# Where the expert weights wait: unit places shifted by half a slot, and one expert sent ahead in the mixer

## The chip, the cores and the metric

The kernel runs on one core of one Trainium2 chip, as one launch. The metric is device time in microseconds (us), the median of several executions. All data are float32 in device memory, and the weights of one layer's experts (96 MiB) do not fit on the chip, so they are streamed in while the layer is computed.

## The reference

A two-layer model over 272 tokens (16 meta tokens, 256 of the sequence) of width 1024. Layer 0 mixes the tokens with an RWKV-7 recurrence beside a gated linear recurrence; layer 1 mixes them with gated linear attention. After each mixer comes a hierarchical mixture of 32 experts: a router picks one of four groups and two experts in it for each token, and each expert computes `silu(h @ w_gate) * (h @ w_up)` and then `@ w_down`. Cut to what matters here:

```python
for layer in range(2):
    h = h + mixer(rms_norm(h, norm))                     # e_w_out / o_w_out is its last product
    hf = rms_norm(h, m_norm[layer])
    for e in range(32):                                  # w_gate, w_up: 1024 x 256; w_down: 256 x 1024
        hid = silu(hf @ w_gate[e]) * (hf @ w_up[e])
        y = y + (hid @ w_down[e]) * combine[:, e:e + 1]  # zero where the token did not choose e
    h = h + y
return rms_norm(h[:, 16:], final_norm)
```

One of an expert's three matrices is 1 MiB.

## The kernel before

**Units and slots.** The 32 experts are worked in eight groups of four. Each group has three units: 3q holds the gate matrices of its four experts, 3q + 1 the up matrices, 3q + 2 the down matrices. So a layer has 24 units of 4 MiB. Four slots of 4 MiB in the tile `M` hold them (`slots`), in the order of `UNIT_SLOT`. Within a slot each expert has 2048 elements per partition, and `0:D` and `D:2 * D` are its two halves. For gate and up the halves are the first and the last four of the eight steps k of the inner dimension; for down they are its two steps k. Beside the slots, some places that are free at the start of the stage take half an expert each, 0.5 MiB: `aside`, which lies in K0, K1, a piece of `M` and `yst[1]`. A first half of an up matrix of unit 4 is kept in each.

**Who sets the order.** SP (SyncE) issues all weight transfers in program order, in `experts(y)` for y = 0, 1. Each wait stands in that same order: a transfer whose place is not free yet holds all those behind it. The place of unit u becomes free when the unit that had the slot before it, `UNIT_PREV[y][u]`, has been multiplied; TensorE then raises `unit_done`. `half_done` is raised after the first half (k below 4) of units 0 and 1. `res_done` counts the parts of the mixer's output product, `oc_set`, `mix_part` and `mixE` other steps of the mixers: these let the first units in while the mixer's last buffers are still in use. In unit 3 a few pieces are split so that each goes out as soon as a part of the output weights has been used.

On TensorE, `loaded(u)` waits for a unit's transfers, `half_gu` multiplies half units of gate or up (L1531) and the loop at L1603 multiplies the down units. Between them TensorE gathers the next group's tokens (L1476), turns back and combines the last group's results (L1484, L1491, L1493). After group 3 there is an overflow pass for experts that more than 32 tokens chose; its three matrices are loaded into a slot after unit 8 is done, and unit 15 follows it. The last down unit of a layer is sent in four pieces by columns (L433).

**Between the layers.** After the first layer's last unit SP sends the second mixer's input weights (`o_w_in`, in 13 pieces through a ring of five places, which lies over slot 0 and part of slot 1) and its output weights (`wout`, two column halves, which lie over slot 3). With piece 8 goes `fnb`, the final norm's gain copied to all partitions, 0.5 MiB, into `H[:, 2, :]`. Then `experts(1)` begins: unit 0 when `mix_part` is 1, units 1 and 2 and three asides when it is 4, unit 3 in two halves at `res_done` 9 and 11, the fourth aside behind it, unit 4 at `half_done` 3, unit 5 in two halves at `half_done` 4 and after unit 1, and from unit 6 on each after its `UNIT_PREV`.

In the first layer unit 1's last expert, first half, goes to `yst[0]` (so that slot place is free for a half of unit 5), unit 3 goes in three pieces, and units 4 and 5 are sent in pieces after `half_done` 1, unit 0, `half_done` 2 and unit 1. From unit 6 on it is as in the second layer.

The general wait is this one:

```python
elif u > 5:
    sp.wait_ge(s("unit_done"), NU * y + UNIT_PREV[y][u] + 1)
```

with `UNIT_PREV` of unit 8 being unit 4, and of unit 9 unit 5, in both layers.

Of the kernel before, what the change touches and what calls it, by code (L numbers as in the profile page):

```python
# [13 lines left out]
P = 128  # L14
# [46 lines left out]
FIRST_LAYER = [UNIT_SLOT[0][:NU - 1].count(j) for j in range(4)]  # L61
OV_SLOT = [1, 0]
# [26 lines left out]
def program(nc, a, out, y_dram):  # L89
    ctx = ExitStack()  # L90
    with ctx:
# [110 lines left out]
        wout = M[:, 37120:45312].rearrange("p (h k d) -> p h k d", h=2, k=KD)  # L202
# [81 lines left out]
        fnb = H[:, 2, :]  # L284
# [7 lines left out]
        def _(sp):  # L292
# [49 lines left out]
            def experts(y):  # L342
# [23 lines left out]
                for u in range(NU):  # L366
# [13 lines left out]
                    if u == 0:  # L380
                        if y == 0:
                            sp.wait_ge(s("oc_set"), NC)
                        else:
                            sp.wait_ge(s("mix_part"), 1)
                    elif u == 1 and y == 1:
                        sp.wait_ge(s("mix_part"), 4)
                    elif u == 3:
                        sp.wait_ge(s("res_done"), (4, 9)[y])
                        sp.dma_start(slots[j][:, 0:2, :], gate[:, 4:6, :]).then_inc(s(f"ld_s{j}"), 16)
                        if y == 0:  # L390
                            sp.wait_ge(s("res_done"), 5)
                            sp.dma_start(slots[j][:, 2, :], gate[:, 6, :]).then_inc(s("ld_wout"), 16)
                            sp.wait_ge(s("res_done"), 6)
                            sp.dma_start(yst[0], up[:, 3, 0:D]).then_inc(s("ld_pv_ys"), 16)
                            sp.dma_start(slots[j][:, 3, :], gate[:, 7, :]).then_inc(s(f"ld_s{j}"), 16)
                            continue
                        sp.wait_ge(s("res_done"), 11)
# [5 lines left out]
                    elif u == 4:  # L403
                        set_aside(2 + y)
                        if y == 0:
                            sp.dma_start(slots[UNIT_SLOT[y][5]][:, 3, 0:D], down[:, 7, 0:D]).then_inc(s("ld_lruw_e5"), 16)
# [21 lines left out]
                    for h in range(1 if u == 3 else 0, 2):  # L428
# [12 lines left out]
                        elif u == 4:  # L441
                            sp.dma_start(slots[j][:, 2 * h:2 * h + 2, 0:D], src[:, 4 + 2 * h:6 + 2 * h, D:2 * D]) \
                                .then_inc(s(f"ld_s{j}"), 16)
                        elif u == 5:
                            if h == 1:
                                sp.wait_ge(s("unit_done"), NU * y + UNIT_PREV[y][u] + 1)
                            sp.dma_start(slots[j][:, :, D * h:D * h + D], src[:, 4:8, D * h:D * h + D]).then_inc(s(f"ld_s{j}"), 16)
# [25 lines left out]
            for g, (c0, w) in enumerate(O_GROUPS):  # L473
# [15 lines left out]
                if g == 8:  # L489
                    sp.dma_start(fnb, a["final_norm"].rearrange("(o d) -> o d", o=1).broadcast_to([P, D])).then_inc(s("ld_wr"), 16)  # L490
# [513 lines left out]
        def _(pe):  # L1004
# [361 lines left out]
            def part(y, n, c0, w, bank, ks=range(8)):  # L1366

                for k in ks:
                    res = ps[:, BANK[y][bank], 0:w]
                    if y:  # L1370
                        w_out = wout[:, c0 // 512, k, c0 % 512:c0 % 512 + w]
                    else:
                        w_out = woutE[:, c0 // 256:(c0 + w) // 256, k, :]
# [83 lines left out]
            def experts(y):  # L1457
# [49 lines left out]
                def loaded(u):  # L1507
                    j = UNIT_SLOT[y][u]
                    pe.wait_ge(s(f"ld_s{j}"), 32 * (FIRST_LAYER[j] * y + UNIT_TURN[y][u] + 1))
                    if y == 0 and u == 1:  # L1510
                        pe.wait_ge(s("ld_pv_ys"), 272)
                    elif y == 0 and u == 3:
                        pe.wait_ge(s("ld_wout"), 80)
                    elif y == 0 and u == 5:
                        pe.wait_ge(s("ld_lruw_e5"), 96)

                def half_gu(u, q, x, ks=range(KD)):
                    if u == 4:
                        pe.wait_ge(s("ld_half"), 64 + 80 * y)
                    for k in ks:  # L1520
                        if x == 0 and k % (4 if q else 2) == 0:
                            pe.wait_ge(s("xg_set"), gathers(y, q, k))
                        for e in range(4):
# [3 lines left out]
                            elif u == 4 and k >= KD // 2 and (e < 3 or y == 1):  # L1527
                                w = gu_w[UNIT_SLOT[y][u]][:, e, k - KD // 2, :]
                            elif u == 1 and y == 0 and k < KD // 2 and e == 3:
# [22 lines left out]
                for q in range(NQ):  # L1552
# [13 lines left out]
                    else:  # L1566
                        if q == NQ - 1:
# [3 lines left out]
                            pe.wait_ge(s("ld_half"), 160)  # L1571
# [27 lines left out]
                    for hf in range(2):  # L1599
                        for k in range(2):  # L1600
                            for e in range(4):
                                r = slice(32 * e, 32 * e + 32)
                                ins = pe.matmul(ps[r, 4 + hf, :], hidT[:, k, r],  # L1603
# [1146 lines left out]
```

## Time and profile before

| | |
|---|---|
| time, median of 3 runs | 788.54 us (788.47 to 789.06) |
| the profiled execution's own time | 786.11 us |
| its span in the profile | 784.2 us |
| TensorE matmuls busy | 715.6 us (91%) |
| weight loads of TensorE busy | 457.2 us (58%) |
| VectorE, ScalarE, GpSimd busy | 324.4, 205.7, 32.1 us |
| read from device memory | 240.00 MB, 307 GB/s over the span |
| chain that ended last | PE 55%, DMA 17%, DVE 4%, issue 2%, SP's queue 2% |

In the profile PE is TensorE, PEld its weight loads, DVE VectorE, ACT ScalarE, POOL GpSimd, SP SyncE; an engine's name with a q is its sequencer, so SPq rows are transfers being issued. L449 is line 449 of the kernel. Times within the profile are counted from the start of the span. The first layer's expert stage runs from about 195 to 412 us, the second mixer to about 571, and the second layer's expert stage from there to the end. A row of a transfer gives the time of its issue; the line "DMA to landing" gives, for the issues of the row above it, how long after the issue the last of the data was reported, least, median and most. Where two transfers are issued back to back the most belongs to the second.

### The profile page before, as it was taken

How to read it: one execution, taken by the hardware profiler on the slowest of the kernel's cores; microseconds unless marked ns; L12 is line 12 of the kernel's file. 1: busy time of each engine (PE TensorE's matmuls, PEld its weight loads, DVE VectorE, ACT ScalarE, POOL GpSimd, SP SyncE). 2: the span in 40 equal slices, each digit the busy share in tenths (PEclk: the TensorE clock that was granted, in tenths of full speed). 3: DMA queues.
4: the chain of work that ended last, by engine and by line, in shares of the span. 5: the costliest groups of instructions: out<-in, count | busy, mean ns of one | idle time of the engine just before them, and what ended most of it. 6: DMA issues, size and time to landing. Idle time of an engine off the chain costs nothing.

```text
span 784.2 us, 16721 instructions
## 1 busy us (share of the span) xinstructions
PE 715.6 (91%) x7436; PEld 457.2 (58%) x7436; DVE 324.4 (41%) x688; ACT 205.7 (26%) x414; POOL 32.1 (4%) x99
## 2 busy tenths in 40 slices
PE   8999999999989999899999999999998977786795
PEld 6777787658645564445537746785764533333442
DVE  7476977535353322332246064542445321221222
ACT  2574577215100000000032354530510000000003
POOL 7006000000000000000000000000000000000000
PEclk9999999999999998899999999999999998988999
DMA  8654113499999999999999722009999999999995
GB/s 265 198 104 144 55 56 111 180 422 365 341 424 420 421 419 421 410 421 420 414 353 371 247 85 78 1 16 418 417 386 422 420 421 420 420 421 421 420 407 197
DMA packets 72069, 242.14 MB, mean 309 GB/s; under 512 B 9846, under 2 KB 37612, under 8 KB 51260
## 3 DMA queue, kind: packets, MB, share of 16 engines
q1 hardware_dynamic: 71788, 240.52, 78.5%
q8 instruction: 59, 0.97, 0.5%
q10 hardware_dynamic: 208, 0.54, 0.2%
q14 instruction: 14, 0.11, 0.0%
HBM read 240.00 MB, written 1.05 MB: 307 GB/s over the span
## 4 chain that ended last, share of the span: by engine, by line
PE 55%; DMA 17%; DVE 4%; issue 2%; SPq 2%; PEld 0%; ACT 0%; PEldq 0%; ACTq 0%
PE ps L1531 10%; PE ps L1852 10%; PE ps L1375 7%; DMA M<-in_m_w_gate_dram 6%; DMA M<-in_m_w_down_dram 6%; PE ps L1476 6%; DMA M<-in_m_w_up_dram 4%; PE ps L1491 4%; PE ps L1603 4%; DVE H L2466 1%; PE ps L1390 1%; SPq L433 1%; PE ps L1746 1%; SPq L449 1%; PE ps L1014 1%
## 5 line engine op out<-in xcount | busy, mean ns | idle before, releaser
L1531 PE MATMUL ps<-M 128*32 128x256 f32 x2016 | 124.5, 396 | 18.4 <-DMA M<-in_m_w_gate_dram 10.8
L1531 PEld LDWEIGHTS ps<-M 128*32 128x32 f32 x2016 | 66.5, 114 | 74.7 <-issue 17.5
L1068 PE MATMUL ps<-M 128*128 128x272 f32 x352 | 85.3, 397 | 1.0 <-DVE M L1981 1.0
L1852 PE MATMUL ps<-M 128*128 128x256 f32 (+2 forms) x288 | 79.9, 434 | 0.0
L1476 PEld LDWEIGHTS ps<-M 128*128 128x128 f32 x608 | 71.5, 192 | 12.2 <-issue 11.7
L1476 PE MATMUL ps<-M 128*128 128x128 f32 x608 | 76.9, 278 | 0.0
L1068 PEld LDWEIGHTS ps<-M 128*128 128x128 f32 x352 | 65.6, 190 | 16.3 <-issue 1.7
L1491 PE MATMUL ps<-M 128*128 128x512 f32 (+1 forms) x120 | 62.6, 646 | 7.3 <-DVE H L2466 5.3
L1603 PE MATMUL ps<-M 128*32 128x512 f32 x448 | 55.8, 643 | 13.3 <-DMA M<-in_m_w_down_dram 13.3
L1852 PEld LDWEIGHTS ps<-M 128*128 128x128 f32 x288 | 53.7, 190 | 22.6 <-issue 15.6
L2463 DVE TENSOR_TENSOR H<-H,ps 128x512 f32<-128x512 f32 x60 | 41.2, 687 | 58.6 <-PE ps L1491 58.3
L1375 PE MATMUL ps<-M 128*128 128x512 f32 (+1 forms) x160 | 57.5, 512 | 0.0
L2442 DVE TENSOR_TENSOR M<-ps,gm 128x512 f32<-128x512 f32 x28 | 19.4, 692 | 64.2 <-PE ps L1476 64.2
L1491 PEld LDWEIGHTS ps<-M 128*128 128x128 f32 (+1 forms) x120 | 19.9, 194 | 42.9 <-DVE H L2463 18.1
L812 ACT ACTIVATE M<-ps 128x272 f32<-128x272 f32 x16 | 6.4, 398 | 143.7 <-PE ps L1484 143.7
L1375 PEld LDWEIGHTS ps<-M 128*128 128x128 f32 x160 | 29.6, 190 | 23.0 <-issue 21.5
L810 ACT ACTIVATE M<-ps 128x256 f32<-128x256 f32 x16 | 6.1, 384 | 132.5 <-PE ps L1531 132.5
L1603 PEld LDWEIGHTS ps<-M 128*32 128x32 f32 x448 | 14.9, 117 | 43.5 <-issue 42.3
L2518 DVE COPY M<-ps 128x512 f32<-128x512 f32 x14 | 9.7, 692 | 59.1 <-PE ps L1603 59.1
L2466 DVE TENSOR_TENSOR H<-H,ps 16x256 f32<-16x256 f32 x32 | 13.3, 414 | 31.6 <-PE ps L1493 31.3
L2513 DVE TENSOR_TENSOR M<-M,ps 128x256 f32<-128x256 f32 x16 | 6.7, 420 | 43.5 <-PE ps L1531 43.5
L818 ACT ACTIVATE M<-ps 128x512 f32<-128x512 f32 x16 | 9.6, 597 | 57.6 <-PE ps L1603 54.6
(462 smaller groups left out, 834.3 us busy)
## 6 DMA issues: line engine op xcount, KB each, us to landing
M<-in_m_w_gate_dram SPq DMA_DIRECT2D x31, 2048.0 KB, 18.5
M<-in_m_w_down_dram SPq DMA_DIRECT2D x26, 2048.0 KB, 21.3
M<-in_m_w_up_dram SPq DMA_DIRECT2D x25, 2048.0 KB, 20.7
M<-in_o_w_in_dram SPq DMA_DIRECT2D x12, 1024.0 KB, 9.1
M<-in_e_w_in_dram SPq DMA_DIRECT2D x11, 1024.0 KB, 6.1
M<-in_m_w_down_dram SPq DMA_DIRECT2D x9, 1024.0 KB, 18.6
M<-in_m_w_up_dram SPq DMA_DIRECT2D x8, 1024.0 KB, 17.5
M<-in_e_w_out_dram SPq DMA_DIRECT2D x4, 1024.0 KB, 5.3
```

The costliest lines, as they stand in the source:

```text
L818: nc.scalar.activation(yst[q % 2][:, 0:512], ps[:, 4, :], ACT.Copy).then_inc(s("ya"), 1)
L1068: ins = pe.matmul(ps[:, n % 4, 0:T], wringE[:, (n // 2) % 4, k, (n % 2) * P:(n % 2) * P + P], (xnE if n else xuE)[:, k], start=(k == 0), s ...
L1375: ins = pe.matmul(res, mixT[:, k, TOK[n]], w_out, start=(k == 0), stop=(k == 7))
L1476: ins = pe.matmul(ps[:, 1 + k // 4, (k % 4) * P:(k % 4) * P + P], xn[:, n, k, :], R[:, n, :], start=(n == 0), stop=(n == nt - 1))
L1491: return pe.matmul(ps[:, bank, :], rt_[:, TOK[n]], ys[:, 512 * hf:512 * hf + 512], start=True, stop=True)
L1531: ins = pe.matmul(ps[32 * e:32 * e + 32, 3 * x, 0:FF], xgT[q % 2][:, k, 32 * e:32 * e + 32], w, start=(k == 0), stop=(k == KD - 1))
L1603: ins = pe.matmul(ps[r, 4 + hf, :], hidT[:, k, r], dn_w[UNIT_SLOT[y][u]][:, e, k, 512 * hf:512 * hf + 512], start=(k == 0), stop=(k == 1))
L1852: ins = pe.matmul(ps[rows, unit % 4, 0:n], lhs(k), rhs(k), start=(k == 0), stop=(k == KD - 1))
L2442: return tt(xgT[q % 2][:, 4 * b:4 * b + 4], ps[:, 1 + b, :].rearrange("p (k t) -> p k t", k=4), gm[:, y, 4 * b:4 * b + 4].unsqueeze(2).to_ ...
L2463: return tt(H[:, n, c], H[:, n, c], ps[:, 6 + j % 2, :], ALU.add)
L2466: ins = tt(H[0:META, 2, c], H[0:META, 2, c], ps[32 * g:32 * g + META, 6 + j % 2, 0:256], ALU.add)
L2518: v.tensor_copy(yst[q % 2][:, 512:1024], ps[:, 5, :]).then_inc(s("yd"), 1)
```

## The change

Eight things are edited; the arithmetic stays as it was.

- **Units 5 and 6, both layers.** The first halves (k = 0) of three of unit 5's down matrices go to unit 4's slot (`D:2 * D`, which unit 4 leaves free), sent when unit 0 is done; their second halves go where the first halves stood in unit 5's slot, sent at `half_done` 2 (4 in the second layer). The first halves of three of unit 6's gate matrices go to unit 5's slot, sent when unit 1 is done, and the rest of unit 6 when unit 2 is done.
- **Units 8 and 9.** As units 4's and 5's slots now also hold parts of units 5 and 6, unit 8 waits for unit 5 and unit 9 for unit 6 (`AFTER`).
- **Second layer, unit 1.** It is sent without the first half of its fourth matrix, which goes to `yst[0]` later, as in the first layer. A half of unit 5's fourth matrix takes the place left free.
- **Second layer, unit 3.** Three pieces at `res_done` 9, 10 and 11, as in the first layer.
- **Output weights.** The second column half is sent as two quarters that lie one behind the other (`woutO`), so that a quarter's place is free when its part is done.
- **Sent in the mixer.** Gate matrix 3 of the second layer's unit 0 goes out right after the last piece of `o_w_in`, and half of unit 4's fourth matrix goes to `H[:, 2, :]` with piece 8.
- **The final norm's gain** is therefore sent into K0, just ahead of unit 8 of the second layer.
- **TensorE** reads the moved halves from their new places, and its waits count the moved transfers.

The diff, cut to its core:

```diff
+MOVED = 3
+AFTER = {8: 5, 9: 6}
...
-        wout = M[:, 37120:45312].rearrange("p (h k d) -> p h k d", h=2, k=KD)
+        wout = M[:, 37120:41216].rearrange("p (k d) -> p k d", k=KD)
+        woutO = M[:, 41216:45312].rearrange("p (g k d) -> p g k d", g=2, k=KD)
...
-        fnb = H[:, 2, :]
+        fnb = K0[:, 0:D]
...
                             sp.wait_ge(s("mix_part"), 1)
+                            sp.dma_start(slots[j][:, 0:3, :], gate[:, 0:3, :]).then_inc(s(f"ld_s{j}"), 16)
+                            continue
                     elif u == 1 and y == 1:
                         sp.wait_ge(s("mix_part"), 4)
+                        but_quarter(u, up[:, 0:4], "ld_pv_ys")
+                        continue
...
-                        if y == 0:
-                            sp.wait_ge(s("res_done"), 5)
...
-                        sp.wait_ge(s("res_done"), 11)
+                        sp.wait_ge(s("res_done"), (5, 10)[y])
+                        sp.dma_start(slots[j][:, 2, :], gate[:, 6, :]).then_inc(s("ld_wout"), 16)
+                        sp.wait_ge(s("res_done"), (6, 11)[y])
+                        sp.dma_start(yst[0], up[:, 3, 0:D]).then_inc(s("ld_pv_ys"), 16)
+                        sp.dma_start(slots[j][:, 3, :], gate[:, 7, :]).then_inc(s(f"ld_s{j}"), 16)
+                        continue
...
-                    elif u == 5 and y == 1:
-                        sp.wait_ge(s("half_done"), 4)
-                    elif u > 5:
-                        sp.wait_ge(s("unit_done"), NU * y + UNIT_PREV[y][u] + 1)
+                    elif u > 6:
+                        sp.wait_ge(s("unit_done"), NU * y + AFTER.get(u, UNIT_PREV[y][u]) + 1)
                     src = (gate, up, down)[kind]
-                    if y == 0 and u == 5:
-                        sp.wait_ge(s("half_done"), 2)
-                        sp.dma_start(slots[j][:, 0:3, 0:D], down[:, 4:7, 0:D]).then_inc(s(f"ld_s{j}"), 16)
-                        sp.wait_ge(s("unit_done"), UNIT_PREV[y][u] + 1)
-                        sp.dma_start(slots[j][:, 0:3, D:2 * D], down[:, 4:7, D:2 * D]).then_inc(s(f"ld_s{j}"), 16)
-                        sp.dma_start(slots[j][:, 3, D:2 * D], down[:, 7, D:2 * D]).then_inc(s("ld_lruw_e5"), 16)
+                    if u == 8 and y == 1:
+                        sp.dma_start(fnb, a["final_norm"].rearrange("(o d) -> o d", o=1).broadcast_to([P, D])).then_inc(s("ld_wr"), 16)
+                    m = MOVED
+                    if u == 5:
+                        sp.wait_ge(s("unit_done"), NU * y + 1)
+                        sp.dma_start(slots[UNIT_SLOT[y][4]][:, 0:m, D:2 * D], down[:, 4:4 + m, 0:D]).then_inc(s("ld_lruw_e5"), 16)
+                        sp.wait_ge(s("half_done"), 2 * y + 2)
+                        sp.dma_start(slots[j][:, 0:3, 0:D], down[:, 4:7, D:2 * D]).then_inc(s(f"ld_s{j}"), 16)
+                        sp.wait_ge(s("unit_done"), NU * y + 2)
+                        sp.dma_start(slots[j][:, 3, D:2 * D], down[:, 7, D:2 * D]).then_inc(s(f"ld_s{j}"), 16)
                         continue
+                    if u == 6:
+                        sp.wait_ge(s("unit_done"), NU * y + 2)
+                        sp.dma_start(slots[UNIT_SLOT[y][5]][:, 0:m, D:2 * D], gate[:, 8:8 + m, 0:D]).then_inc(s("ld_pv_ys"), 16)
+                        sp.wait_ge(s("unit_done"), NU * y + 3)
+                        sp.dma_start(slots[j][:, 0:3, D:2 * D], gate[:, 8:11, D:2 * D]).then_inc(s(f"ld_s{j}"), 16)
+                        sp.dma_start(slots[j][:, 3, :], gate[:, 11, :]).then_inc(s(f"ld_s{j}"), 16)
+                        continue
...
-                    for h in range(2):
-                        sp.dma_start(wout[:, h], a["o_w_out"][0].rearrange("(k p) d -> p k d", p=P)[:, :, 512 * h:512 * h + 512]) \
-                            .then_inc(s("ld_wout"), 16)
+                    w_out = a["o_w_out"][0].rearrange("(k p) d -> p k d", p=P)
+                    sp.dma_start(wout, w_out[:, :, 0:512]).then_inc(s("ld_wout"), 16)
+                    for x in range(2):
+                        sp.dma_start(woutO[:, x], w_out[:, :, 512 + 256 * x:768 + 256 * x]).then_inc(s("ld_wout"), 16)
...
                 if g == 8:
-                    sp.dma_start(fnb, a["final_norm"].rearrange("(o d) -> o d", o=1).broadcast_to([P, D])).then_inc(s("ld_wr"), 16)
+                    sp.dma_start(H[:, 2, :], a["m_w_up"][1].rearrange("e (p k) f -> p e (k f)", k=KD)[:, 7, D:2 * D]).then_inc(s("ld_half"), 16)
+            sp.dma_start(slots[0][:, 3, :], a["m_w_gate"][1].rearrange("e (p k) f -> p e (k f)", k=KD)[:, 3]).then_inc(s("ld_s0"), 16)
             experts(1)
...
+                                w = dn_w[UNIT_SLOT[y][u]][:, e, k, 512 * hf:512 * hf + 512]
+                                if u == 5 and e < MOVED:
+                                    w = dn_w[UNIT_SLOT[y][5 - (k == 0)]][:, e, 1 - k, 512 * hf:512 * hf + 512]
```

## Rows read from the trace of the kernel before

**Rows 1.** TensorE's waits, 185 to 566 us: total us, times, longest (first line).

```profile
PE ps L1491 <- DVE H L2466: 5.3, 7, 0.8
...
```

**Rows 2.** TensorE's waits, 565 to 784 us, first line.

```profile
PE ps L1603 <- DMA M<-in_m_w_down_dram: 13.3, 4, 3.3
...
```

**Rows 3.** TensorE in order of time: start, length, instructions, idle before and its releaser.

```profile
632.80 3.66 PE L1531 MATMUL ps<-M 128*32 128x256 f32 x64 [2.38 <-DMA M<-in_m_w_gate_dram]
```

**Rows 4.** Windows: PE, PEld, DVE, ACT, POOL busy us; clock, DMA share, GB/s.

```profile
235.00:240.00 5.00, 5.00 (x48) 3.29 (x44) 0.72 (x2) 0.60 (x1) 0.00 (x0) 1.00 1.01 416
...
570.00:575.00 5.00, 4.77 (x64) 3.37 (x67) 2.83 (x12) 1.69 (x3) 0.00 (x0) 1.00 0.94 350
...
610.00:615.00 5.00, 4.64 (x70) 2.62 (x70) 0.69 (x1) 0.39 (x1) 0.00 (x0) 1.00 1.01 421
```

**Rows 5.** SP in order of time: issue of unit 9, first layer.

```profile
237.86 0.88 SPq L449 DMA_DIRECT2D M<-in_m_w_gate_dram  x2
```

**Rows 6.** SP in order of time: issue of unit 9, second layer.

```profile
608.60 0.88 SPq L449 DMA_DIRECT2D M<-in_m_w_gate_dram  x2
```

**Rows 7.** Line L449, first layer: issue (ns, time) and landing of units 7, 8, 11.

```profile
L449 SPq DMA_DIRECT2D M<-in_m_w_up_dram x1: 1067/1067/1067, 219.4 to 219.4; - x1
DMA to landing us min/median/max: 17.5/17.5/17.5
...
L449 SPq DMA_DIRECT2D M<-in_m_w_down_dram x2: 368/418/467, 228.0 to 228.4; - x2
...
DMA to landing us min/median/max: 13.9/16.1/18.4
...
L449 SPq DMA_DIRECT2D M<-in_m_w_down_dram x2: 368/420/472, 253.1 to 253.5; - x2
...
DMA to landing us min/median/max: 18.6/20.9/23.2
```

**Rows 8.** Line L449, second layer: unit 0 into an empty queue.

```profile
L449 SPq DMA_DIRECT2D M<-in_m_w_gate_dram x2: 368/420/471, 527.3 to 527.7; - x2
...
DMA to landing us min/median/max: 7.9/10.9/13.9
```

**Rows 9.** Line L449, first layer: units 15 and 21.

```profile
L449 SPq DMA_DIRECT2D M<-in_m_w_gate_dram x2: 368/419/470, 304.6 to 305.1; - x2
...
DMA to landing us min/median/max: 14.2/16.5/18.7
...
L449 SPq DMA_DIRECT2D M<-in_m_w_gate_dram x2: 368/420/471, 367.6 to 368.0; - x2
...
DMA to landing us min/median/max: 12.4/14.7/17.0
```

**Rows 10.** Line L433, first layer: first half of the last down unit.

```profile
L433 SPq DMA_DIRECT2D M<-in_m_w_down_dram x2: 3524/4183/4842, 378.4 to 382.0; - x2
...
DMA to landing us min/median/max: 18.6/19.0/19.5
```

**Rows 11.** TensorE in order of time: units 11 and 23 (first half), first layer.

```profile
280.67 3.64 PE L1603 MATMUL ps<-M 128*32 128x512 f32 x32
...
401.62 1.92 PE L1671 MATMUL ps<-M 128*32 128x512 f32 x16 [0.47 <-ACT M L814]
```

**Rows 12.** Line L449, second layer: units 7 and 8.

```profile
L449 SPq DMA_DIRECT2D M<-in_m_w_up_dram x2: 368/420/472, 592.3 to 592.7; - x2
...
DMA to landing us min/median/max: 15.7/17.9/20.2
...
L449 SPq DMA_DIRECT2D M<-in_m_w_down_dram x2: 368/420/472, 600.1 to 600.5; - x2
...
DMA to landing us min/median/max: 17.8/20.1/22.4
```

**Rows 13.** Line L484: issues of the output weights.

```profile
L484 SPq DMA_DIRECT2D M<-in_o_w_out_dram x2: 2877/2891/2905, 410.4 to 413.4; - x2
```

**Rows 14.** TensorE in order of time: first product with the output weights.

```profile
530.65 1.98 PE L1375 MATMUL ps<-M 128*128 128x512 f32 x4
```

More of the change, by code:

```diff
@@ L404, in experts @@
                         set_aside(2 + y)
-                        if y == 0:
-                            sp.dma_start(slots[UNIT_SLOT[y][5]][:, 3, 0:D], down[:, 7, 0:D]).then_inc(s("ld_lruw_e5"), 16)
+                        sp.dma_start(slots[UNIT_SLOT[y][5]][:, 3, 0:D], down[:, 7, 0:D]).then_inc(s("ld_lruw_e5"), 16)
                         if y == 0:
@@ L429, in experts @@
+                    for h in range(2):
                         if u == NU - 1:
@@ L441, in experts @@
                         elif u == 4:
[L442 to L447, printed above, removed]
+                            es = slice(2 * h, 2 * h + 2 - h)
+                            sp.dma_start(slots[j][:, es, 0:D], src[:, 4 + es.start:4 + es.stop, D:2 * D]).then_inc(s(f"ld_s{j}"), 16)
                         else:
@@ L1369, in part @@
                     res = ps[:, BANK[y][bank], 0:w]
-                    if y:
-                        w_out = wout[:, c0 // 512, k, c0 % 512:c0 % 512 + w]
+                    if y and c0 == 0:
+                        w_out = wout[:, k, :]
                     else:
-                        w_out = woutE[:, c0 // 256:(c0 + w) // 256, k, :]
+                        w_out = woutO[:, c0 // 256 - 2:(c0 + w) // 256 - 2, k, :] if y else woutE[:, c0 // 256:(c0 + w) // 256, k, :]
                         res = res.rearrange("p (g d) -> p g d", d=256)
@@ L1509, in loaded @@
                     pe.wait_ge(s(f"ld_s{j}"), 32 * (FIRST_LAYER[j] * y + UNIT_TURN[y][u] + 1))
[L1510 to L1515, printed above, removed]
+                    if u == 1:
+                        pe.wait_ge(s("ld_pv_ys"), 272 + 48 * y)
+                    elif u == 3:
+                        pe.wait_ge(s("ld_wout"), (80, 144)[y])
+                    elif u == 5:
+                        pe.wait_ge(s("ld_lruw_e5"), 96 + 32 * y)
+                    elif u == 6:
+                        pe.wait_ge(s("ld_pv_ys"), 288 + 48 * y)
                 def half_gu(u, q, x, ks=range(KD)):
                     if u == 4:
-                        pe.wait_ge(s("ld_half"), 64 + 80 * y)
+                        pe.wait_ge(s("ld_half"), 64 + 96 * y)
                     for k in ks:
@@ L1526, in half_gu @@
                                 w = aside[y][e][:, FF * k:FF * k + FF]
-                            elif u == 4 and k >= KD // 2 and (e < 3 or y == 1):
+                            elif u == 4 and k >= KD // 2 and e < 3:
                                 w = gu_w[UNIT_SLOT[y][u]][:, e, k - KD // 2, :]
-                            elif u == 1 and y == 0 and k < KD // 2 and e == 3:
+                            elif u == 4 and k >= KD // 2 and y == 1:
+                                w = H[:, 2, FF * (k - KD // 2):FF * (k - KD // 2) + FF]
+                            elif u == 6 and k < KD // 2 and e < MOVED:
+                                w = gu_w[UNIT_SLOT[y][5]][:, e, k + KD // 2, :]
+                            elif u == 1 and k < KD // 2 and e == 3:
                                 w = yst[0][:, FF * k:FF * k + FF]
@@ L1602, in experts @@
                                 r = slice(32 * e, 32 * e + 32)
-                                ins = pe.matmul(ps[r, 4 + hf, :], hidT[:, k, r],
-                                                dn_w[UNIT_SLOT[y][u]][:, e, k, 512 * hf:512 * hf + 512], start=(k == 0), stop=(k == 1))
+                                w = dn_w[UNIT_SLOT[y][u]][:, e, k, 512 * hf:512 * hf + 512]
+                                if u == 5 and e < MOVED:
+                                    w = dn_w[UNIT_SLOT[y][5 - (k == 0)]][:, e, 1 - k, 512 * hf:512 * hf + 512]
+                                ins = pe.matmul(ps[r, 4 + hf, :], hidT[:, k, r], w, start=(k == 0), stop=(k == 1))
                         ins.then_inc(s("dn_done"), 1)
```

10 lines of the change are left out of this document (2 added, 8 removed).

## The prediction

> **What bounds the kernel now.** I read four views in this order. First the page: TensorE is busy for 715.6 us of 784.2, but the DMA row of the 40 slices also stands at its ceiling through both expert stages, so the page alone does not say which of the two sets the pace. Second, TensorE's waits, and they separate the layers. From 185 to 566 us, which holds the first layer's expert stage and the second layer's mixer, sixteen kinds of wait are listed, the longest 5.3 us in all, and none of them names a DMA [rows 1]. From 565 us on its first lines all name weights, the largest 13.3 us in four waits for a down unit [rows 2]. So the first layer is paced by TensorE and VectorE with the weights ahead of them, and the second layer by the weight stream, from unit 9's wait of 2.38 us at 632.8 on, the first on a DMA [rows 3]. Third, the windows: the stream moves 416 to 421 GB/s where it runs, and falls to 350 only in the 5 us around 573 [rows 4]. Fourth, issue and landing of single units: they tell how far ahead a unit lies.
>
> What the reader should take from this: a microsecond gained by the stream in the first layer is worth nothing unless it was late there; one lost is worth nothing until the lead is used up; in the second layer each counts in full. A unit is 4 MiB, 4.19 MB, and takes 10.0 us at 421 GB/s; I call the time by which a unit lands later than before its lag.
>
> **What the change does to the stream.** Counting the code's issues in MiB, up to the moment unit 3 is done both kernels have sent 32 in either layer: units 0 to 7. Unit 7 is sent when unit 3 is done in both. The kernel before sends unit 8 when unit 4 is done (228.0 us in the first layer, 600.1 in the second) and unit 9 when unit 5 is done. The changed kernel keeps part of unit 5 in unit 4's place and part of unit 6 in unit 5's, so unit 8 must wait until unit 5 is done and unit 9 until unit 6 is. On SP's queue everything behind that wait is held too. What is bought is that 1.5 MiB of unit 5 and 1.5 MiB of unit 6 go out a step earlier. That is the step I look at: unit 5 is finished only at 237.9 us in the first layer [rows 5] and 608.6 in the second [rows 6], by a TensorE and VectorE chain that waits for no DMA, so no earlier weight moves it.
>
> **First layer: a hole of about 5 us.** Unit 7's second transfer is issued at 219.4 us and lands 17.5 later, at 236.9; unit 8's second at 228.4 and lands 18.4 later, at 246.8 [rows 7]. Between them lie 9.9 us, the pace of a full queue. In the changed kernel nothing stands behind unit 7 until 237.9, one us after the last of its data has landed. Lower bound of the lag: unit 8 moves at the full pace from its issue on, 237.9 + 10.0 = 247.9, lag 1.1. Upper bound: a cold start as at 527.3, where the second transfer of 4 MiB lands at 527.7 + 13.9 = 541.6, which is 14.3 after the first issue [rows 8]; 237.9 + 14.3 = 252.2, lag 5.4. The cold start is the nearer row, since here too the queue is empty when the issue comes; I take 5.0.
>
> The trace shows the stream giving back some of this. Unit 15 lands at 305.1 + 18.7 = 323.8, unit 21 at 368.0 + 17.0 = 385.0 [rows 9]: 61.2 us for six units that need 59.8 at 421 GB/s. The 1.4 us lost there are small holes that a late stream fills. So the lag at the layer's end is 5.0 - 1.4 = 3.6. The first half of the last down unit lands at 382.0 + 18.6 = 400.6 [rows 10] and TensorE starts on it at 401.6 [rows 11]: a lead of 1.0. Unit 11, the last before the overflow pass, lands at 253.5 + 23.2 = 276.7 [rows 7] and is used at 280.7 [rows 11]: lead 4.0, a slip of 1.0 that the wait at the end contains, as the slip of the layer is the largest of these and not their sum. Slip: 3.6 - 1.0 = 2.6 us; by the bounds 0 (1.1 is less than the 1.4 given back) and 4.4 (5.4 with nothing given back). The earlier parts of units 5 and 6 bring nothing here, as TensorE did not wait for them.
>
> The slip passes through the mixer unchanged, for that is TensorE's own chain.
>
> **Second layer: a lead gained and lost.** Gate expert 3 (1 MiB) and half an expert of unit 4 (0.5 MiB, into H) now leave during the mixer, when the stream is idle: 1.5 MiB, 3.7 us of stream. The final norm's row (0.5 MiB, 1.2 us) moves the other way, from the mixer to just ahead of unit 8. Net 1 MiB, 2.5 us, if the queue never runs dry. It does, by the same wait. Unit 7 lands at 592.7 + 20.2 = 612.9 before [rows 12]; with 3.7 less ahead of it, at 609.2. Unit 8 is issued at 608.6 [rows 6], 0.6 before that, which is too little: data stops before its landing is reported and starts after its issue. Unit 8 lands at 600.5 + 22.4 = 622.9 before [rows 12]. After: if the issue just keeps the queue going, 609.2 + 1.2 + 10.0 = 620.4, a gain of 2.5; if it starts cold, 608.6 + 14.3 + 1.2 = 624.1, a loss of 1.2. The hole is shorter than the first layer's, so no row is nearer; I take 623, no change. From there the stream is full to the end in both kernels, so what unit 8 has lost the end has lost.
>
> The hole around 573 us [rows 4] stays: both kernels have filled every place by then and wait for the first half of unit 0. The split of unit 3's second half and the place in yst only add room there (from 18 to 19 MiB), and 19 MiB that started 1.5 earlier run out no later than 18 did.
>
> **The rest at nothing.** The output weights' second half in quarters: the old halves are issued from 410.4 on [rows 13] and first used at 530.6 [rows 14]; 120 us cover any slowing, and the ring loads behind them wait for TensorE anyway. If that cover were gone it would cost at most the 2.9 us that one issue takes [rows 13]. Six more issues on SP, 0.4 to 0.5 us each [rows 7], lie beside the stream. Matmuls read other addresses in the same shapes and number.
>
> **A page against this.** The Trainium skill (DMA: Bandwidth & Descriptors, Anatomy of one DMA — SWDGE (gpsimd) path) fits a transfer as a fixed 2.0 us, mostly completion, plus its bytes at 436 GB/s. By it, as an estimate, a unit on an empty queue would take 2.0 + 9.6 = 11.6 us, against the 14.3 measured here on SP's queue; unit 8's lag would be 2.7 and the sum 0.3 for the first layer less 1.5 for the second, 787.3. That result falls under rival A below.
>
> **Sum.** 2.6 + 0 = 2.6 us. The profiled execution took 786.11 us (span 784.2 and 1.9 around it), 2.4 less than the median 788.54 of the timed runs; I put the difference on the median: 788.54 + 2.6 = 791.1.
>
> **Rivals.**
> A. Restarts are cheap and the holes are absorbed: unit 8 in the first layer lags 1.1 (the lower bound) to 2.4, which the 1.4 given back and the lead of 1.0 swallow, and the second layer keeps a quarter of its 2.5, 0.6. For it: the first layer's record of no DMA waits [rows 1]. Against: the cold start [rows 8]. Time 788.54 - 0.6 = 787.9, no change.
> B. The second layer keeps its lead: faster. One mechanism: unit 8 of the second layer joins a queue that still runs. It decides at 608.6: unit 7 must land some 2 us after that instead of 0.6. For it: engines' landings of one unit are spread, so the slowest may still be busy at the issue. Price 2.5, with the first layer absorbed as in A: 786.0.
> C. The hole is full-sized and never given back: 4.4 in the first layer and 1.2 in the second, 5.6: 794.1. For it: the 1.4 is only what little holes were worth; against: the same holes cannot reopen for a late stream.
>
> **How the numbers follow.** Forecast 0.52, A 0.25, B 0.15, C 0.08. About 0.2%, 1.6 us, is what the measurement can tell. The forecast's own range is 789.3 to 793.5, and 0.85 of it is slower by more than that; slower is 0.52 x 0.85 + 0.08 = 0.52; same is the rest of the forecast (0.08), A but for its better end (0.22) and a little of B (0.01): 0.31; faster 0.17. The range takes in B's price and C: 786.0 to 794.0.
>
> **What would show it.** Right: SP issues unit 8 near 238 and 609 us (later by the slip); the DMA share between 235 and 240 us falls well under the 1.01 of now [rows 4]; unit 8 lands near 252; TensorE's first wait on a DMA in the first layer stands ahead of the last down unit, 2 to 3 us long; the second layer's unit 8 lands 12 to 15 us after its issue. Wrong: unit 8 of the first layer lands before 249, or no DMA appears among the first layer's waits (A); the second layer's DMA share stays at 1.0 through 610 us (B). A mixer that grows would upset the part costed at nothing.

## The result and the profile after

The changed kernel took 792.25 us, median of 5 runs (790.37 to 793.79), where the kernel before took 788.54. Its ratio to the kernel before is 1.0064 (95% interval 1.0041 to 1.0087), which is 5.0 us of 788.54 (3.2 to 6.9). It is slower, as forecast; the forecast's 2.6 us is too small. The profiled execution took 790.37 us with a span of 788.6, against 786.11 and 784.2: 4.4 us more in the span.

The waits of TensorE first, 185 to 566 us, in the kernel after. In [rows 1] no line named a DMA; here two do.

```profile
PE ps L1502 <- DVE H L2485: 5.3, 7, 0.8
PE ps L1548 <- DMA M<-in_m_w_gate_dram: 2.9, 1, 2.9
...
PE ps L1623 <- DMA M<-in_m_w_down_dram: 0.9, 1, 0.9
```

From 565 us on the weights lead as in [rows 2], now with the gate matrices first.

```profile
PE ps L1548 <- DMA M<-in_m_w_gate_dram: 14.6, 4, 4.2
PE ps L1623 <- DMA M<-in_m_w_down_dram: 13.1, 4, 3.4
```

The windows of the kernel after, columns as in [rows 4], show where the stream stops. Between 230 and 240 us it ran at its full share before (1.01 in both windows); now it moves 151 GB/s in the second five microseconds. In the second layer the hole near 573 us stands a little later and there is a new one behind 610 us.

```profile
230.00:235.00 5.00, 4.80 (x42) 2.59 (x46) 0.84 (x2) 0.98 (x2) 0.00 (x0) 1.00 0.72 295
235.00:240.00 5.00, 5.00 (x64) 3.73 (x60) 1.38 (x2) 0.00 (x0) 0.00 (x0) 1.00 0.53 151
240.00:245.00 5.00, 3.91 (x51) 1.60 (x44) 1.83 (x5) 0.38 (x1) 0.00 (x0) 1.00 1.02 429
...
575.00:580.00 5.00, 4.59 (x72) 2.79 (x68) 3.25 (x15) 2.08 (x4) 0.00 (x0) 1.00 0.84 306
...
610.00:615.00 5.00, 5.00 (x64) 3.09 (x60) 1.38 (x2) 0.32 (x1) 0.00 (x0) 1.00 0.66 184
```

SP in order of time in the kernel after: unit 7, then nothing until unit 8 at 236.42, when unit 5 is done (the answer to [rows 5]); the first weights sent when `mix_part` is 1, at 530.04; the norm's row and unit 8 of the second layer (the answer to [rows 6]); and the first issue of the output.

```profile
217.12 0.89 SPq L458 DMA_DIRECT2D M<-in_m_w_up_dram  x2
236.42 0.88 SPq L458 DMA_DIRECT2D M<-in_m_w_down_dram  x2
...
530.04 0.37 SPq L388 DMA_DIRECT2D M<-in_m_w_gate_dram  x1
...
611.52 0.34 SPq L424 DMA_DIRECT2D K<-in_final_norm_dram  x1
611.91 0.95 SPq L458 DMA_DIRECT2D M<-in_m_w_down_dram  x2
...
783.92 0.36 SPq L504 DMA_DIRECT2D out_dram<-M  x1
```

The same marks in the kernel before:

```profile
218.57 1.89 SPq L449 DMA_DIRECT2D M<-in_m_w_up_dram  x2
...
527.28 0.88 SPq L449 DMA_DIRECT2D M<-in_m_w_gate_dram  x2
...
779.61 0.36 SPq L493 DMA_DIRECT2D out_dram<-M  x1
```

**Three stretches.** Unit 7's issue stands anywhere from 216.4 to 221.7 us in the fourteen profiles. The difference arises before the expert stage: from TensorE's first expert product to that issue all fourteen take 23.64 to 23.73 us (194.93 to 218.57 in the kernel before, 193.47 to 217.12 after). So the parts of units 5 and 6 that go out earlier gain nothing up to there, and landings and ends are best counted from marks inside the kernel. I use three stretches: I, from unit 7's issue to TensorE's start on the first half of the last down unit; II, from there to the second layer's first weights; III, from there to the first issue of the output. For the kernel before they are 183.05 (218.57 to the 401.62 of [rows 11]), 125.66 and 252.33 us. For the kernel after I is 404.38 - 217.12 = 187.26, II 125.66, III 253.88. The change adds 4.2 us in the first layer, nothing in the mixer, 1.55 in the second layer: 5.8, of which its span shows 4.4, as this execution reached unit 7 1.45 us sooner.

### The profile page after: what moved, and what is told of

Its sections match the earlier page's. It is cut to its first block, busy times and chain, and to the rows that moved or that the text cites. A ratio compares the mean times of both kernels' runs of the same rounds, so it can differ in the third digit from the quotient of the medians.

```text
span 788.6 us, 16731 instructions
## 1 busy us (share of the span) xinstructions
PE 716.2 (91%) x7436; PEld 457.1 (58%) x7436; DVE 324.3 (41%) x688; ACT 205.7 (26%) x414; POOL 31.8 (4%) x99
## 4 chain that ended last, share of the span: by engine, by line
PE 51%; DMA 22%; DVE 4%; issue 2%; SPq 2%; ACT 0%; PEld 0%; PEldq 0%; ACTq 0%
PE ps L1871 10%; PE ps L1548 10%; DMA M<-in_m_w_down_dram 10%; DMA M<-in_m_w_gate_dram 8%; PE ps L1386 7%; PE ps L1487 5%; DMA M<-in_m_w_up_dram 4%; PE ps L1623 3%; PE ps L1502 3%; PE ps L1401 1%; DVE H L2485 1%; PE ps L1765 1%; PE ps L1025 1%; SPq L446 1%; PE ps L1421 1%
## 5 line engine op out<-in xcount | busy, mean ns | idle before, releaser
L1548 PE MATMUL ps<-M 128*32 128x256 f32 x2008 | 129.1, 407 | 22.5 <-DMA M<-in_m_w_gate_dram 17.4
L1502 PE MATMUL ps<-M 128*128 128x512 f32 (+1 forms) x120 | 60.6, 626 | 7.4 <-DVE H L2485 5.3
L1623 PE MATMUL ps<-M 128*32 128x512 f32 x448 | 54.1, 626 | 14.1 <-DMA M<-in_m_w_down_dram 14.1
L1386 PE MATMUL ps<-M 128*128 128x512 f32 (+1 forms) x160 | 57.5, 512 | 0.0
L1623 PEld LDWEIGHTS ps<-M 128*32 128x32 f32 x448 | 14.7, 114 | 42.8 <-issue 41.7
L2485 DVE TENSOR_TENSOR H<-H,ps 16x256 f32<-16x256 f32 x32 | 13.3, 415 | 37.0 <-PE ps L1504 36.6
L1011 POOL TENSOR_SCALAR M<-M,rs 128x512 f32<-128x512 f32 x1 | 1.6, 1567 | 556.1 <-DVE rs L1987 556.1
## 6 DMA issues: line engine op xcount, KB each, us to landing
M<-in_m_w_down_dram SPq DMA_DIRECT2D x9, 1024.0 KB, 18.7
```

The source lines that it names most:

```text
L1386: ins = pe.matmul(res, mixT[:, k, TOK[n]], w_out, start=(k == 0), stop=(k == 7))
L1502: return pe.matmul(ps[:, bank, :], rt_[:, TOK[n]], ys[:, 512 * hf:512 * hf + 512], start=True, stop=True)
L1548: ins = pe.matmul(ps[32 * e:32 * e + 32, 3 * x, 0:FF], xgT[q % 2][:, k, 32 * e:32 * e + 32], w, start=(k == 0), stop=(k == KD - 1))
L1623: ins = pe.matmul(ps[r, 4 + hf, :], hidT[:, k, r], w, start=(k == 0), stop=(k == 1))
L2485: ins = tt(H[0:META, 2, c], H[0:META, 2, c], ps[32 * g:32 * g + META, 6 + j % 2, 0:256], ALU.add)
```

## The experiments

All ratios are to the kernel before on the same chip, where its median was between 785.5 and 788.5 us. The stretches are read from each kernel's own profile as above.

| kernel | I | II | III | ratio (95% interval) |
|---|---|---|---|---|
| before | 183.05 | 125.66 | 252.33 | |
| after | 187.26 | 125.66 | 253.88 | 1.0064 (1.0041, 1.0087) |
| after again | 187.05 | 125.65 | 254.91 | 1.0065 (1.0044, 1.0085) |
| after, first layer undone | 183.02 | 125.65 | 253.63 | 1.0005 (0.9988, 1.0022) |
| after, second layer undone | 187.28 | 127.34 | 253.64 | 1.0070 (1.0046, 1.0094) |
| after, units 8 and 9 in halves | 183.49 | 128.52 | 254.74 | 1.0018 (0.9995, 1.0041) |
| after, gate matrix 3 not sent ahead | 187.12 | 125.67 | 253.94 | 1.0072 (1.0048, 1.0097) |
| after, no order shifted | 183.10 | 125.66 | 253.10 | 1.0007 (0.9989, 1.0026) |
| before + the wait, first layer | 187.15 | 127.34 | 252.32 | 1.0046 (1.0027, 1.0065) |
| before + the wait, second layer | 183.04 | 125.66 | 252.33 | 1.0005 (0.9989, 1.0021) |
| before + a longer wait, first layer | 193.14 | 125.66 | 252.28 | 1.0127 (1.0103, 1.0151) |
| after + products ahead of the wait | 186.97 | 125.65 | 254.26 | 1.0083 (1.0060, 1.0106) |
| second layer only, in halves | 182.93 | 125.66 | 250.52 | 0.9986 (0.9969, 1.0003) |
| the same again | 183.16 | 125.66 | 250.44 | 0.9969 (0.9947, 0.9992) |

The theory: the later wait of unit 8 in the first layer empties the queue, and the lost stream time comes back at the layer's end as TensorE's waits. The rival: the loss is in the second layer, or comes from the other edits.

### One layer undone

In one kernel the first layer's units 5, 6, 8 and 9 are sent as before, in the other the second layer's; all else stays as changed. `SHIFT` is (0, 1) in the one and (1, 0) in the other; `SPLIT` is (0, 0) in both.

```diff
+SHIFT = (0, 1)
...
-                    elif u > 6:
-                        sp.wait_ge(s("unit_done"), NU * y + AFTER.get(u, UNIT_PREV[y][u]) + 1)
+                    elif u > 6 or u == 6 and not SHIFT[y]:
+                        sp.wait_ge(s("unit_done"), NU * y + (AFTER.get(u, UNIT_PREV[y][u]) if SHIFT[y] and not (SPLIT[y] and u in (8, 9)) else UNIT_PREV[y][u]) + 1)
```

> First layer: units 5, 6, 8 and 9 are sent as in the kernel before; the second layer and all else as in the changed kernel. Theory (the loss is the hole that unit 8's later issue leaves in the weight stream, in both layers): the first layer has no wait on a DMA again, the second mixer starts as early as before, and only the second layer's 0 to 1.5 us are left: 788.5 to 790. Rival (the loss comes from the mixer's rearranged transfers or from the second layer alone): no better than the changed kernel, 792.

> Second layer: units 5, 6, 8 and 9 are sent as before; the first layer keeps the shift, and the expert sent in the mixer, the two places and the norm's row ahead of unit 8 stay. Theory: the first layer's slip of 2.4 to 2.8 us remains; the second layer now keeps its lead of 1 MiB, 2.5 us: 788.3 to 789. The DMA share stays near 1 from 605 to 615 us. Rival (the second layer's moved transfers bring nothing by themselves): 791 to 792.

Undone in the first layer: 787.11 us, ratio 1.0005; stretch I is 183.02 again and the first layer shows no wait on a DMA. The loss goes with the first layer's order. Undone in the second: 791.27, ratio 1.0070, where the theory expected less than the kernel after. That was a miss. With unit 6 waiting for unit 2 again, the lead is lost at another place, as the windows of this kernel show: a share of 0.85 for ten microseconds, where the kernel before had 1.02 and 404 GB/s in the first five.

```profile
575.00:580.00 5.00, 4.85 (x72) 3.03 (x72) 3.19 (x17) 1.69 (x3) 0.00 (x0) 1.00 0.85 311
580.00:585.00 5.00, 4.34 (x73) 3.00 (x70) 2.08 (x6) 0.38 (x1) 0.00 (x0) 1.00 0.85 299
```

### The wait alone, in either layer

To the kernel before only the later wait of units 8 and 9 is added, in the first layer (below) or with `y == 1` in the second.

```diff
-                        sp.wait_ge(s("unit_done"), NU * y + UNIT_PREV[y][u] + 1)
+                        sp.wait_ge(s("unit_done"), NU * y + (u - 3 if u in (8, 9) and y == 0 else UNIT_PREV[y][u]) + 1)
```

> The kernel before with one edit: in the first layer unit 8 waits for unit 5 and unit 9 for unit 6; no piece is moved. Theory (the wait alone makes the hole, and what TensorE then waits for at the end of the layer, with the lower clock after it, is the loss): ratio 1.005 to 1.008, 4 to 6 us; DMA share under 0.6 between 235 and 240 us; first waits on a DMA in the first layer, 2 to 4 us. Rival (the moved halves of units 5 and 6, or SP's longer queue of issues, cost the time): within 1 us of the kernel before.

> The kernel before with the same one edit in the second layer only. Theory (a later issue costs only where the queue is empty by then): without the bytes sent ahead the queue runs to about 610 us and unit 8 is issued at 608.6, so the hole is at most 1 us: 0 to 0.8 us, ratio up to 1.001. Rival (the wait costs the second layer, where each microsecond of stream counts, at least what it costs the first): 4 us or more.

In the first layer the wait alone gives 789.2 us, 1.0046, and stretch I of 187.15: 4.1 of the changed kernel's 4.2. The ratio is a little under the expected 1.005, which its interval holds; this profiled execution, 790.85, stands above its median by the 1.7 that its stretch II is longer. Its window and its start on the last down unit:

```profile
235.00:240.00 5.00, 5.00 (x56) 3.56 (x52) 1.38 (x2) 0.12 (x1) 0.00 (x0) 1.00 0.45 110
```

```profile
404.82 3.62 PE L1671 MATMUL ps<-M 128*32 128x512 f32 x16 [2.07 <-DMA M<-in_m_w_down_dram]
```

In the second layer the same wait costs nothing: 786.08 us, 1.0005, stretch III 252.33 to the hundredth. Its issue comes at 607.15, and the queue still has work: the share stays at 1.00.

```profile
605.00:610.00 5.00, 5.00 (x56) 2.93 (x52) 1.38 (x2) 0.60 (x1) 0.00 (x0) 1.00 1.00 387
```

So here a later issue was free while the queue had work, and cost time where it ran dry.

### A longer wait

Is the price that of the stop itself, or of each microsecond? Here units 8 and 9 of the first layer both wait for unit 6, in the kernel before; the changed kernel was timed again beside it.

```diff
-                        sp.wait_ge(s("unit_done"), NU * y + UNIT_PREV[y][u] + 1)
+                        sp.wait_ge(s("unit_done"), NU * y + (6 if u in (8, 9) and y == 0 else UNIT_PREV[y][u]) + 1)
```

> The kernel before, with units 8 and 9 of the first layer both waiting until unit 6 is done (near 242.8 us, where the one-part kernel that waits for unit 5 issued unit 8 at 237.0). Theory (each microsecond in which the empty queue waits is a microsecond of the whole kernel, as nothing is given back): 5.8 us more than the 1.0046 of the shorter wait, 1.012 (1.010 to 1.014). Rival (what costs is that TensorE stops at all, a fixed price of a wait with its clock at half, and the stream gives back most of a longer hole): 1.0046 to 1.007.

> The changed kernel again, beside the two others on the same chip. Both theories expect what was measured first, 1.0064 (1.0041 to 1.0087): unit 8 of the first layer issued near 236.5 us, TensorE's first wait on a DMA in that layer at the gate matrices of the last group (2 to 3 us).

794.99 us, 1.0127; the changed kernel again 791.05, 1.0065. Unit 8 is issued at 242.27, 25.1 us after unit 7 instead of 19.3, so 5.8 later, and stretch I grows by 6.0 (187.15 to 193.14). It is one for one within 0.2 us; the rival's fixed price is excluded. The stream time that is missing between 230 and 245 us grows alike. By the DMA shares it is, as an estimate, 3.5 us with the wait (0.85, 0.45 and 1.02 in the three windows) and 9.9 us with the longer one (0.74, 0.00 and 0.28), where stretch I grew by 4.1 and 10.1. In this kernel the queue stood empty:

```profile
235.00:240.00 5.00, 5.00 (x62) 3.70 (x58) 1.38 (x2) 0.00 (x0) 0.00 (x0) 1.00 0.00 2
240.00:245.00 5.00, 3.91 (x51) 1.60 (x44) 1.80 (x5) 0.38 (x1) 0.00 (x0) 1.00 0.28 82
```

### The clock behind the wait

After TensorE's wait of 2.85 us for unit 21 the kernel after runs the 64 matmuls in 5.35 us, not 3.66; the second row is the window in which they run, with a granted clock of 0.50.

```profile
388.39 5.35 PE L1548 MATMUL ps<-M 128*32 128x256 f32 x64 [2.85 <-DMA M<-in_m_w_gate_dram]
...
404.38 1.92 PE L1690 MATMUL ps<-M 128*32 128x512 f32 x16 [0.47 <-ACT M L825]
```

```profile
389.00:392.00 3.00, 3.00 (x36) 1.54 (x32) 0.00 (x0) 0.00 (x0) 0.00 (x0) 0.50 1.01 404
```

Does the fall add to the time? Products that nobody reads fill the wait:

```diff
+                        if q == NQ - 1 and y == 0:
+                            keep_busy(5, 7)
                         loaded(3 * q)
```

> The changed kernel, with five products on ones (about 0.5 us each) ahead of the last group's gate matrices in the first layer, where TensorE waits 2.9 us for unit 21 and then runs its 64 matmuls in 5.35 us instead of 3.66, with the clock at half. Theory (the stream is what is late): the 64 matmuls take 3.7 us again, but the last down unit's halves still land near 404.0 and 409.8 us, where TensorE came at 404.4 and 410.5, so at most 0.6 us is saved: 0.999 to 1.000 of the changed kernel, 1.0055 to 1.0065 of the kernel before. Rival (the clock's fall is a cost of its own): 1.7 us saved, 1.004 of the kernel before or less.

```profile
384.65 4.46 PE L1025 MATMUL ps<-ones 128*128 128x512 f32 x10
389.04 3.66 PE L1548 MATMUL ps<-M 128*32 128x256 f32 x64
...
403.54 1.92 PE L1692 MATMUL ps<-M 128*32 128x512 f32 x16 [0.68 <-DMA M<-in_m_w_down_dram]
```

The clock holds, and stretch I is 186.97 against 187.05 and 187.26: TensorE now waits for the last down unit instead. 792.15 us, 1.0083 (1.0060 to 1.0106): the rival's 1.004 lies outside, and the theory's 1.0055 to 1.0065 meets only the lower end. The products took longer than the wait, so the 64 matmuls start 1.2 us later after unit 7's issue than in the kernel after; what decides is the 0.68 us for which TensorE then still waits for the weights. At this place the stream decides and the clock's fall lies in its shadow. It is not so at the last down unit, after which the last weights land before TensorE comes to them: there a fall lengthens stretch II, from 125.66 to 127.34 in two kernels (the row at 404.82 above, 3.62 us for 1.92) and to 128.52 in a third. The length of the wait does not foretell it: in the changed kernel's second profile TensorE waited 1.90 us at that place and kept its clock, in the kernel with the second layer undone 1.89 us and lost it.

### What the lead in the second layer is worth

Three kernels: the changed one with gate matrix 3 sent with the rest of unit 0 when `mix_part` is 1, not ahead in the mixer; the changed one with no order shifted (`SHIFT = (0, 0)`), which keeps everything sent ahead; the changed one with units 8 and 9 in halves, the first half sent as early as before (in both layers).

```diff
-            sp.dma_start(slots[0][:, 3, :], a["m_w_gate"][1].rearrange("e (p k) f -> p e (k f)", k=KD)[:, 3]).then_inc(s("ld_s0"), 16)
```

```diff
+                    if SPLIT[y] and u in (8, 9):
+                        for h in range(2):
+                            if h:
+                                sp.wait_ge(s("unit_done"), NU * y + AFTER[u] + 1)
+                            sp.dma_start(slots[j][:, :, D * h:D * h + D], src[:, 8 + 4 * (u == 9):12 + 4 * (u == 9), D * h:D * h + D]).then_inc(s(f"ld_s{j}"), 16)
+                        continue
```

> The changed kernel, with gate matrix 3 of the second layer sent with the other three instead of in the mixer: 1 MiB, 2.5 us of stream, less ahead. Theory: unit 8's landing is set by its own issue, as the queue is empty by then, so the lead was lost anyway: 792 to 793, at most 0.8 above the changed kernel, and the hole around 611 us closes. Rival (bytes sent ahead count in full whatever the queue does): 794.7.

> The changed kernel without the shift in either layer: only the expert sent in the mixer, the two more places, the quarters and the moved norm row are left. Theory (what is sent ahead is lost again where the slots are full and TensorE has not freed one, around 575 to 590 us): within 1 us of the kernel before, ratio 0.999 to 1.001. Rival (the lead of 1 MiB counts): 2.5 us faster, 0.997.

> The changed kernel, but units 8 and 9 go out in two halves in both layers: the first half at the old moment (unit 4, unit 5 done), into the half of the slot that is free then, the second when unit 5, unit 6 is done. Theory: 2 MiB more in the queue close both holes; no wait on a DMA in the first layer, unit 8 of the second layer lands 2 to 3 us earlier than before, all told 785.5 to 786.5. Rival A of the prediction turned round (the holes cost nothing, something else does): 791 to 792.

Without the matrix ahead: 791.0 us, 1.0072, stretch III 253.94 against 253.88. The 1 MiB sent ahead buys nothing; the hole near 575 us goes (share 1.00) while the one behind 610, which was expected to close, stays (0.75). With everything ahead and no shift: 786.7, 1.0007, stretch III 253.10; the lead is lost in holes at 570 to 585 us (shares 0.87, 0.85, 0.94). This and the kernel with the second layer undone share their second layer and give 253.1 and 253.6; the four profiles of the changed second layer give 253.6 to 254.9.

In halves: 787.67, 1.0018 (0.9995 to 1.0041), a miss, as 785.5 to 786.5 were expected, with no wait on a DMA in the first layer. Stretch I is 183.49, so the split gives back all but 0.4 us of the first layer's loss; then a wait of 2.12 us at the last down unit was followed by a fall of the clock, and II took 128.52:

```profile
399.92 3.08 PE L1705 MATMUL ps<-M 128*32 128x512 f32 x16 [2.12 <-DMA M<-in_m_w_down_dram]
```

III, 254.74, gained nothing, though its hole behind 610 us was closed too (share 1.01). The profile shows two things that worked against it. From 570 to 585 us the stream was idle for longer than in the kernel after (shares 0.95, 0.77 and 0.88 for 1.01, 0.84 and 1.01). And behind TensorE's last wait for weights the granted clock was 0.56: the 32 matmuls took 6.37 us, for 3.64 at a clock of 1.00 in the kernel before. No row behind them waits for a DMA, so here TensorE and not the stream set the end.

```profile
746.57 6.37 PE L1638 MATMUL ps<-M 128*32 128x512 f32 x32 [3.31 <-DMA M<-in_m_w_down_dram]
```

What each of the two cost was not separated, and there is one profile of this kernel.

### A version that is faster

The first layer as before; in the second the changed order with units 8 and 9 in halves, and the norm's row (1.2 us of stream) sent behind the last weights. Against the kernel before:

```diff
+SHIFT = (0, 1)
+SPLIT = (0, 1)
...
             experts(1)
+            sp.dma_start(fnb, a["final_norm"].rearrange("(o d) -> o d", o=1).broadcast_to([P, D])).then_inc(s("ld_wr"), 16)
```

> First layer sent as in the kernel before; second layer as in the changed one, but units 8 and 9 in two halves at the old and the new moment, and the norm's row after the last weights. Theory: no hole after 585 us and 0.5 MiB less in the stream, so 0.5 to 1.5 us faster than the kernel before, ratio 0.998 to 0.9995. Rival (the landing of the slowest of the 16 engines, not the bytes, sets the end): within 0.5 us of it.

> Once more the kernel that leaves the first layer as it was, keeps the second layer's edits, sends its units 8 and 9 in two halves and the norm's row behind the last weights. In its first profile the stretch from the first weights sent at the mixer's first part to the first issue of the output took 250.5 us, where the kernel before takes 252.3; the two medians gave 0.9986 (0.9969 to 1.0003). Theory (with the hole closed the lead is kept, 1.8 us of it): the stretch near 250.5 again and 0.9975 to 0.999. Rival (the first profile fell well): the stretch at 252 to 253 and 0.9995 to 1.001.

785.34 us with 0.9986 (0.9969 to 1.0003), then 783.83 with 0.9969 (0.9947 to 0.9992). Stretch III is 250.52 and 250.44, 1.8 to 1.9 us under the kernel before in both, which both intervals hold; the first of them also reaches 1, the second does not, and its 0.9969 is a little better than was expected. The second one's marks and the window where the changed kernel had its second hole:

```profile
216.54 1.87 SPq L471 DMA_DIRECT2D M<-in_m_w_up_dram  x2
...
525.36 0.37 SPq L390 DMA_DIRECT2D M<-in_m_w_gate_dram  x1
...
775.80 0.36 SPq L518 DMA_DIRECT2D out_dram<-M  x1
```

```profile
605.00:610.00 5.00, 5.00 (x60) 3.02 (x56) 1.38 (x2) 0.60 (x1) 0.00 (x0) 1.00 1.02 408
610.00:615.00 5.00, 4.67 (x50) 2.05 (x42) 1.11 (x2) 0.38 (x1) 0.00 (x0) 1.00 1.02 408
```

What of the gain is the norm's row and what the halves was not separated.

## Why the prediction was right in direction and short in size

- **The wait and where it bites: right.** Unit 8 was issued 19.30 us after unit 7; unit 9 of the kernel before, which waits for the same unit 5, was issued 19.29 after it. No earlier weight moved it. The wait alone makes the first layer's loss.
- **The cold start: right in size.** Counted from unit 7's issue unit 8 landed at 246.8 - 218.57 = 28.2 before and, by the row below, at 236.8 + 13.3 - 217.12 = 33.0 after: a lag of 4.8, for a term of 5.0. From its first issue to its last landing it took 13.7 us, and 13.7 and 13.1 in the two kernels with the wait alone and the longer wait. By the Trainium skill (DMA: Bandwidth & Descriptors, Anatomy of one DMA — SWDGE (gpsimd) path), whose fit for GpSimd's path is 2.0 us plus bytes at 436 GB/s, the estimate was 11.6; these transfers on SP's queue took 1.5 to 2.1 us longer, and the measurement decides. Rival A, which rested on cheap restarts, falls.

```profile
L458 SPq DMA_DIRECT2D M<-in_m_w_down_dram x2: 367/419/471, 236.4 to 236.8; - x2
...
DMA to landing us min/median/max: 7.5/10.4/13.3
```

- **"The 1.4 us lost there are small holes that a late stream fills": wrong, and the main miss.** In the kernel after the first half of the last down unit landed at 385.3 + 18.7 = 404.0, by the row below, 186.9 after unit 7's issue; before at 400.6, 182.0 after it [rows 10]. The lag there is still 4.9; nothing was given back. The longer wait, one for one, says the same. I had taken two landings [rows 9] and the pace of a full queue and called the difference holes. The window between them, in the kernel before, was there to be read, and it has none; at 419 GB/s it moved 25.6 MB in 61 us, where six units are 25.2, so the time went into bytes:

```profile
L446 SPq DMA_DIRECT2D M<-in_m_w_down_dram x2: 4627/4801/4975, 380.6 to 385.3; - x2
...
DMA to landing us min/median/max: 18.7/19.5/20.3
```

```profile
324.00:385.00 61.00, 57.83 (x602) 33.05 (x601) 20.48 (x36) 4.91 (x11) 0.00 (x0) 1.00 1.01 419
```

The reading that the stream falls only around 573 us was too narrow as well: from 195 to 200 us the kernel before has a share of 0.46. As that lies ahead of unit 7, the sum does not change.

- **The lead of 1.0: nearly.** TensorE started 0.4 us after the landing, 0.1 in the second profile of the same kernel; 0.6 to 0.9 of the 1.0 could be used. With 4.9 for 3.6 and 0.6 for 1.0 the first layer's term is the 4.2 that was measured, for 2.6; its upper bound, 5.4 - 1.0 = 4.4, held it.
- **Where TensorE first waits: too narrow.** I named the last down unit, though my own sum had a slip of 1.0 at unit 11. There the first wait stands, by the row below, 0.95 us long and 0.98 in the second profile. Behind it one profile has 2.85 us at unit 21's gate matrices, the other 1.5 there and 1.9 at the last down unit. The same late stream ends stretch I within 0.2 us in both.

```profile
280.17 3.64 PE L1623 MATMUL ps<-M 128*32 128x512 f32 x32 [0.95 <-DMA M<-in_m_w_down_dram]
```

- **The mixer at nothing: right,** 125.66 in both.
- **The second layer at zero: wrong, by 1.3 to 2.6 us in four profiles,** past the upper bound of 1.2. That bound was a cold start with the norm's row ahead, and unit 8 had one: the norm's row was issued at 611.52, in a microsecond with a share of 0.16, and unit 8 landed at 612.4 + 14.2 = 626.6 by the row below, 14.7 after its issue. Counted from the layer's first weights that is 96.6 us, for 622.9 - 527.3 = 95.6 before: 1.0 later, inside the bound. The rest of this profile's 1.55 came behind unit 8, where I had put nothing; what made it is not shown. What was sent ahead was to pay for this and did not: by the runs above it is lost in holes near 575 us, while the next transfer waits for its place (7.7 us in the kernel after, until TensorE lets SP go on at 575.84). The middle of two ends, when the lead had no free place to go to, was the wrong choice.

```profile
L458 SPq DMA_DIRECT2D M<-in_m_w_down_dram x2: 435/452/469, 611.9 to 612.4; - x2
...
DMA to landing us min/median/max: 9.1/11.7/14.2
```

- **The cases.** By the stretches it was rival C (full-sized, not given back, 5.6) that came true, with a chance of 0.08; the ratio's 5.0 us lies between the forecast and it, nearer to C. What I held against C, that "the same holes cannot reopen for a late stream", spoke of holes that were not there. The measured 792.25 lies inside the forecast's own range, but with two terms of the sum too small, 4.2 for 2.6 and 1.55 for 0: the width of the range held it, not the sum. Rivals A and B are out: the first layer does wait, and the share behind 610 us fell to 0.66.

## What to carry to other kernels

In a stream that runs full to the end, a microsecond for which the queue is empty stays lost to the end of the layer: count it whole, less only the lead of the last unit (here 4.9 less 0.6 us), and check a presumed reserve against the DMA share of that window, not against the distance of two landings. A later issue is free while the queue still has work and costs one for one from there on, so when places are shared, send the half whose place is free and let only the other wait. Data sent ahead is worth something only if there is a place to send the next data into.

## What was not expected of the hardware

The time to unit 7's issue differed by 5 us between executions of the same code (216.5 to 221.7 in the eight profiles that send the first layer's units in the old order up to there), while the stretches behind it repeat: I within 0.25 us over six profiles of the old order, II within 0.02 wherever the clock held. Reading stretches from marks in the trace separated effects of 1 to 2 us that medians with intervals of about 0.2% could barely tell from nothing. And a fall of TensorE's clock from 2.4 to 1.2 GHz (granted 1.00 to 0.50) cost at most 0.3 us in the first layer where more weights were waited for behind it, and 1.7 and 2.9 us at the layer's last down unit, where they were not; why one wait of 1.9 us brought it and another did not is open.
